# Value products of the last four sample sequences moved behind the first tile's u gathers

**Profile.** One profiled execution on the slowest core, in us unless ns is written; L12 is line 12 of the kernel. 1 busy time (PEld: TensorE's weight loads), 2 busy tenths in 40 slices (PEclk: granted clock), 3 DMA queues, 4 the chain that ended last, 5 costly groups with the idle time before them and its releaser, 6 DMA issues.

```text
span 4320.4 us, 47441 instructions
## 1 busy us (share of the span) xinstructions
PE 2864.8 (66%) x16977; PEld 1791.7 (41%) x16977; DVE 2477.1 (57%) x5662; ACT 632.6 (15%) x1258; POOL 2418.4 (56%) x2485
## 2 busy tenths in 40 slices
PE   6999888698884767758876676757444455333354
PEld 4767555477774434426544354525111122000010
DVE  3558354213878499957644584675466467567411
ACT  3223343101211134411101011000000000000000
POOL 1000034321554677767667676676776677777675
PEclk8999989798897888979888788878566656665656
DMA  6543499985997999999999999999999999999999
GB/s 248 203 165 127 135 360 364 378 331 200 383 386 277 415 397 369 360 414 421 421 414 420 420 409 407 420 418 419 392 409 399 400 415 413 411 420 420 363 417 355
DMA packets 459142, 1565.22 MB, mean 362 GB/s; under 512 B 50486, under 2 KB 99863, under 8 KB 436860
## 3 DMA queue, kind: packets, MB, share of 16 engines
q0 software_dynamic: 351376, 1271.99, 74.3%
q1 hardware_dynamic: 104652, 269.22, 16.3%
q10 hardware_dynamic: 2880, 20.97, 1.3%
HBM read 1514.97 MB, written 47.14 MB: 362 GB/s over the span
## 4 chain that ended last, share of the span: by engine, by line
POOL 29%; DMA 20%; PE 17%; issue 12%; DVE 9%; POOLq 1%; ACT 1%; SPq 0%; DVEq 0%; ACTq 0%
DMA v_rows<-in_peer_v,expertsT 14%; POOL u_rows L1028 13%; POOL v_rows L1041 12%; PE ps_bank L1225 6%; PE ps_y L1395 5%; POOL v_rows_extra L1041 3%; DVE u_rows L2119 3%; DMA u_rows<-in_peer_u,experts 3%; DMA v_rows<-in_cache_v 2%; PE ps_bank L1231 2%; DMA v_rows_extra<-in_peer_v,expertsT 1%; DVE neg_max L1662 1%; PE ps_y L1353 1%; PE ps_bank L1144 0%; PE ps_y L1331 0%
## 5 line engine op out<-in xcount | busy, mean ns | idle before, releaser
L2119 DVE CUSTOM_DVE_ANT_0 u_rows<-u_rows,h_rows 128x1024 f32<-128x1024 f32 x1056 | 1292.3, 1225 | 1111.5 <-DMA u_rows<-in_peer_u,experts 939.0
L1028 POOL DMA_INDIRECT u_rows<-in_peer_u,experts x1024 | 1086.6, 1061 | 463.0 <-issue 286.6
L1395 PE MATMUL ps_y<-v_rows,w_columns 128*32 128x512 f32 x3552 | 660.6, 880 | 923.5 <-DMA v_rows<-in_peer_v,expertsT 882.4
L1041 POOL DMA_INDIRECT v_rows<-in_peer_v,expertsT x888 | 941.1, 1060 | 493.0 <-PE ps_y L1395 249.0
L1395 PEld LDWEIGHTS ps_y<-v_rows,w_columns 128*32 128x32 f32 x3552 | 133.4, 139 | 1308.2 <-issue 1305.4
L1225 PE MATMUL ps_bank<-weights,turned_a 128*128 128x256 f32 (+1 forms) x2688 | 614.6, 389 | 16.9 <-DVE u_then_b L1763 8.5
L1225 PEld LDWEIGHTS ps_bank<-weights,turned_a 128*128 128x128 f32 (+1 forms) x2688 | 509.0, 191 | 155.6 <-issue 77.3
L1231 PE MATMUL ps_bank<-turned_a,weights 128*128 128x256 f32 (+1 forms) x1280 | 271.4, 372 | 0.9 <-ACT turned_a L1419 0.9
L1395 PE MATMUL ps_y<-v_rows_extra,w_columns 128*32 128x512 f32 x672 | 144.1, 1005 | 188.1 <-DMA v_rows_extra<-in_peer_v,expertsT 187.3
L237 POOL DMA_DIRECT2D w_in_buf<-in_w_in x13 | 11.6, 891 | 440.3 <-DVE w_in_low L416 440.3
L1231 PEld LDWEIGHTS ps_bank<-turned_a,weights 128*128 128x128 f32 x1280 | 233.0, 202 | 59.4 <-issue 33.7
(11 more groups left out here) (288 smaller groups left out, 3547.3 us busy)
## 6 DMA issues: line engine op xcount, KB each, us to landing
u_rows<-in_cache_kT POOLq DMA_DIRECT2D x128, 512.0 KB, 6.4
v_rows<-in_cache_v POOLq DMA_DIRECT2D x128, 512.0 KB, 6.3
weights<-in_w_gates SPq DMA_DIRECT2D x48, 1024.0 KB, 8.3
weights<-in_peer_w_q SPq DMA_DIRECT2D x40, 1024.0 KB, 7.7
w_in_buf<-in_w_in POOLq DMA_DIRECT2D x14, 2048.0 KB, 8.9
weights<-in_w_att_out SPq DMA_DIRECT2D x20, 1024.0 KB, 8.2
weights<-in_w_gm_out SPq DMA_DIRECT2D x20, 1024.0 KB, 8.2
weights<-in_w_out SPq DMA_DIRECT2D x20, 1024.0 KB, 8.2
```

Source lines behind the costliest of these rows:

```text
L1028: pool.indirect_dma_start(ur[:, slot, :], None, g.peer_u, bass.IndirectOffsetOnAxis(ap=col, axis=0)).then_inc(s_ur[slot], 16)
L1041: pool.indirect_dma_start((vx if other else vr)[:, slot, :], None, g.peer_v, bass.IndirectOffsetOnAxis(ap=idxT[:, t % 3, k:k + 1], axis=0) ...
L1395: last = nc.tensor.matmul(ps_y[32 * j:32 * (j + 1), b:b + CB], wcol[:, base:base + 32], (vx if four[j][0] else vr)[:, four[j][1], b:b + CB ...
L2119: nc.vector.tensor_tensor_reduce(ur[:, slot, :], ur[:, slot, :], hrow[:, t % 2, :], 1.0, 0.0, ALU.mult, ALU.add, a[:, s:s + 1]).then_inc(s ...
```

**Old kernel.**

| what | value |
|---|---|
| median of 3 runs | 4336.41 us |
| lowest, highest | 4332.21, 4340.12 us |
| span of the profiled execution | 4320.4 us |
| PE busy | 2864.8 us (66%) |
| VectorE (DVE) busy | 2477.1 us (57%) |
| GpSimd (POOL) busy | 2418.4 us (56%) |
| moved by DMA | 1565.22 MB, mean 362 GB/s |
| cache key pages issued | 128, from 535.0 to 915.7 us |
| cache value pages issued | 128, from 545.2 to 1024.2 us |
| first u gather in the chain of waits | 1085.45 us |

**Task.**

```python
def diff_attend(q, k, v, q_pos, k_pos, lam):
    s = jnp.einsum('bqhmd,bkhmd->bhmqk', q, k, preferred_element_type=jnp.float32) * (ATT_DH ** -0.5)
    s = jnp.where(k_pos[None, :] <= q_pos[:, None], s, -jnp.inf)
    p = jax.nn.softmax(s, axis=-1)
    a = p[:, :, 0] - lam * p[:, :, 1]
    return jnp.einsum('bhqk,bkhe->bqhe', a.astype(v.dtype), v)

def attend_sample(q, k, v, lam):
    pk = cache_k[l][page_table].reshape(DB, past_len, ATT_HEADS, 2, ATT_DH)
    pv = cache_v[l][page_table].reshape(DB, past_len, ATT_HEADS, ATT_VD)
    k_all = jnp.concatenate([pk, k], axis=1)
    v_all = jnp.concatenate([pv, v], axis=1)
    return diff_attend(q, k_all, v_all, pos_s, k_pos_s, lam)

# in peer(), for each token: 8 heads x 16 experts out of 16384
    a = jnp.einsum('td,thkd->thk', xb, u_tab[idx], preferred_element_type=jnp.float32)
    wgt = (g * jax.nn.gelu(a, approximate=False)).astype(xb.dtype)
    return jnp.einsum('thk,thkd->td', wgt, v_tab[idx])
```

**Modification.** The value products (`so`) of sequences 4 to 7 leave the front. They become steps `sval` of the background, one for each of the first 16 ticks of tile 0. Their page loads stand among tile 0's u gathers on GpSimd. `SATT_STEPS` falls from 44 to 37. The new values, the results and the probabilities of the last two sequences get other buffers, the zeroing of `wcol` comes later, and so does the first load of `xy`.

```diff
-SATT_STEPS = 4 * NSEQ + 12
+SVAL_FROM = 4
+SATT_STEPS = 4 * NSEQ + 5
+SVAL_STEPS = 4 * (NSEQ - SVAL_FROM) + 1
...
-            (every("mix", 4), 168, 220))
+            (every("mix", 4), 168, 220),
+            (every("sval", 0), 0, SVAL_STEPS))
...
+        saT_columns = wcol[:, 0:AT].rearrange("p (b n c) -> p b n c", b=2, c=32)
+        def saT(s):
+            return saT_pages[:, s % 2] if s < NSEQ - 2 else saT_columns[:, s % 2]
-        sprob, vnew = prob_sample, hrow[0:NDEC, 0, :]
-        sao = hrow[:, 1, 0:2 * QB].rearrange("p (b n) -> p b n", b=2)
+        sprob, vnew = prob_sample, xy[0:NDEC, :]
+        sao = yg[:, 0:2 * QB].rearrange("p (b n) -> p b n", b=2)
...
                     if (kind, k) == ("mix", 33):
-                        filled(sp, ("so", 4 * NSEQ - 1))
-                        for b in range(2):
-                            sp.wait_ge(s_sst2[b], 16 * H * NSEQ // 2)
                         load_h2(0)
                         load_h2(1)
-                        sp.dma_start(xy[:], g.x2[0:P, :]).then_inc(s_x, 16)
...
+                        if t == 1 and tick == 0:
+                            filled(sp, ("so", 4 * NSEQ - 1))
+                            sp.dma_start(xy[:], g.x2[0:P, :]).then_inc(s_x, 16)
...
                     if n == 0:
+                        filled(pool, ("ss", 4 * NSEQ - 1))
                         pool.wait_ge(s_fh, FH_EXPERTS)
...
-                nc.gpsimd.memset(wcol[:], 0.0).then_inc(s_zero, 1)
...
+                def after_values(y):
+                    for n in range(4 * y + VP, 4 * y + VP + 4):
+                        if n < NSEQ * NPAGES:
+                            v_page(n)
+                    if y % 4 == 3 and y // 4 + 1 < NSEQ:
+                        new_values(y // 4 + 1)
...
+                def behind_first_tile(i):
+                    y = 4 * SVAL_FROM + (i - 8) // 4
+                    if i % 4 == 0 and 4 * SVAL_FROM + SBANKS <= y < 4 * NSEQ:
+                        after_values(y)
+                    if i >= 28 and (i - 28) % 16 == 0 and SVAL_FROM + (i - 28) // 16 < NSEQ:
+                        store_sample(SVAL_FROM + (i - 28) // 16)
+                    if i == 100:
+                        filled(pool, ("so", 4 * NSEQ - 1))
+                        nc.gpsimd.memset(wcol[:], 0.0).then_inc(s_zero, 1)
                 for k in range(SATT_STEPS):
                     satt(k)
-                filled(pool, ("so", 4 * NSEQ - 1))
-                for b in range(2):
-                    pool.wait_ge(s_sst2[b], 16 * H * NSEQ // 2)
+                for y in range(4 * SVAL_FROM, 4 * SVAL_FROM + SBANKS):
+                    after_values(y)
                 for t in range(TILES + 1):
...
                             u_rows(t, i * nu // P)
+                        if t == 0:
+                            behind_first_tile(i)
...
+                def sval(p, k):
+                    if k < SVAL_STEPS - 1:
+                        sample_values(4 * SVAL_FROM + k)
...
+                def sval(p, k, quarter):
+                    if quarter == 0 and 1 <= k:
+                        add_values(4 * SVAL_FROM + k - 1)
```

More of the change, by code:

```diff
@@ L521 @@
 ESTEP = list(range(2, 18))
-SATT_STEPS = 4 * NSEQ + 12
+SVAL_FROM = 4
+SATT_STEPS = 4 * NSEQ + 5
+SVAL_STEPS = 4 * (NSEQ - SVAL_FROM) + 1
 def every(kind, p):
-    n = {"att": lambda: att_steps(p), "mix": lambda: MIX_STEPS + (EARLY_STEPS if p in FUSED else 0), "satt": lambda: SATT_STEPS}[kind]()
+    n = {"att": lambda: att_steps(p), "mix": lambda: MIX_STEPS + (EARLY_STEPS if p in FUSED else 0), "satt": lambda: SATT_STEPS, "sval": lambda: SVAL_STEPS}[kind]()
     return [(kind, p, k) for k in range(n)]
@@ L636, in units @@
                 out += [("sa", (k - 8) // 4), ("sb", (k - 8) // 4)]
-            if 0 <= k - 9 < 4 * NSEQ:
+            if 0 <= k - 9 < 4 * SVAL_FROM:
                 out += [("so", k - 9)]
+        if kind == "sval" and k < SVAL_STEPS - 1:
+            out += [("so", 4 * SVAL_FROM + k)]
         return out
@@ L642, in tail_phase @@
         for key in units(*step):
-            if step[0] == "satt":
+            if step[0] in ("satt", "sval"):
                 n = len(place) - main
@@ L748, in tail_phase @@
         AT = 2 * (NPAGES + 1) * 32
-        saT = spare[:, 0:AT].rearrange("p (b n c) -> p b n c", b=2, c=32)
+        saT_pages = spare[:, 0:AT].rearrange("p (b n c) -> p b n c", b=2, c=32)
+        saT_columns = wcol[:, 0:AT].rearrange("p (b n c) -> p b n c", b=2, c=32)
+        def saT(s):
+            return saT_pages[:, s % 2] if s < NSEQ - 2 else saT_columns[:, s % 2]
         qkT = spare[:, AT:AT + 2 * H * NS].rearrange("p (n h t) -> p n h t", n=2, h=H)
-        sprob, vnew = prob_sample, hrow[0:NDEC, 0, :]
-        sao = hrow[:, 1, 0:2 * QB].rearrange("p (b n) -> p b n", b=2)
+        sprob, vnew = prob_sample, xy[0:NDEC, :]
+        sao = yg[:, 0:2 * QB].rearrange("p (b n) -> p b n", b=2)
         X = B[:].rearrange("p k c -> p (k c)").rearrange("p (i n) -> p i n", i=2)
@@ L952, in mix @@
                             sp.dma_start(at(g.h2, t), M[0:r, i, :]).then_inc(s_xst, 16)
-                background = {"att": att, "mix": mix}
+                background = {"att": att, "mix": mix, "sval": lambda p, k: None}
                 def load_h2(f):
@@ L1083, in satt @@
                                 k_pair(n)
[L1084 to L1096, removed]
+                    if 0 <= k - 10 < 4 * SVAL_FROM:
+                        after_values(k - 10)
@@ new lines, in satt, with store_sample @@
+                    if k >= 14 and (k - 14) % 4 == 0 and (k - 14) // 4 < SVAL_FROM:
+                        store_sample((k - 14) // 4)
+                def after_values(y):
[4 more added lines that the diff above has]
+                        new_values(y // 4 + 1)
+                def store_sample(s):
+                    taken(pool, ("so", 4 * s + 3))
+                    for h in range(H):
+                        row = 32 * (h % 4) + h * NDEC
+                        pool.dma_start(g.att[NP + s * NDEC:NP + (s + 1) * NDEC, h * VD:(h + 1) * VD],
+                                     sao[row:row + NDEC, s % 2, (h // 4) * VD:(h // 4 + 1) * VD]).then_inc(s_sst2[s % 2], 16)
@@ L1336, in satt @@
                         fills(last, ("sb", s))
[L1337 to L1362, removed]
@@ L1363, in _, with sample_values @@
-                background = {"att": att, "mix": mix, "satt": satt}
+                    if 0 <= k - 9 < 4 * SVAL_FROM:
+                        sample_values(k - 9)
+                def sample_values(y):
+                    s = y // 4
+                    if y % 4 == 0:
+                        taken(pe, ("sa", s))
+                        taken(pe, ("sb", s))
+                    dst = open_bank(pe, ("so", y))
+                    last_part = y % 4 == 3
+                    for hh in range(2):
+                        c = hh * VD
+                        for u in range(4):
+                            n = 4 * y + u
+                            if hh == 0:
+                                pe.wait_ge(s_svp[n % VP], 16 * (n // VP + 1))
+                            for j in range(4):
+                                h = 4 * hh + j
+                                last = nc.tensor.matmul(dst[32 * j:32 * (j + 1), c:c + VD], saT(s)[:, n % NPAGES, :],
+                                                        svr[:, n % VP, h * VD:(h + 1) * VD], start=u == 0, stop=u == 3 and not last_part)
+                        if last_part:
+                            if hh == 0:
+                                pe.wait_ge(s_vn, 16 * (s + 1))
+                            for j in range(4):
+                                h = 4 * hh + j
+                                last = nc.tensor.matmul(dst[32 * j:32 * (j + 1), c:c + VD], saT(s)[0:NDEC, NPAGES, :],
+                                                        vnew[:, h * VD:(h + 1) * VD], start=False, stop=True)
+                    fills(last, ("so", y))
@@ L1364, in _ @@
+                def sval(p, k):
+                    if k < SVAL_STEPS - 1:
+                        sample_values(4 * SVAL_FROM + k)
+                background = {"att": att, "mix": mix, "satt": satt, "sval": sval}
                 for kind, p, k in FRONT:
@@ L1397, in add_rows @@
                     last.then_inc(s_v, GP4)
-                for b in range(SBANKS):
-                    taken(pe, last_in[b])
                 for t in range(TILES + 1):
@@ L1405, in _ @@
                         if t == 0 and tick == 20:
+                            for b in range(SBANKS):
+                                taken(pe, last_in[b])
                             turn_experts(0)
@@ L1575, in satt @@
                         filled(act, ("sa", s))
-                        if s >= 2:
+                        if 2 <= s < NSEQ - 2:
                             filled(act, ("so", 4 * (s - 2) + 3))
```

(22 more changed lines are left out.)

**Effect.** Run time went up by 0.6%.

The change made the kernel slower: 4360.01 us (median of 4 runs, 4355.09 to 4368.7) against 4336.0 us before, ratio 1.006, 95% interval 1.0044 to 1.0075, so 24 us. Tile 1's first v gather starts at 1385.8 us before and 1413.6 us after, 27.8 us later, which is the timed difference within 4 us. The change therefore acts before tile 1, and the rest of the difference between the two spans lies within what executions differ by.

The account below looks back on a forecast made before the run. It took full DMA engines (first attention), nearly full PE (beside mix 0) and both (tile 0) as limits. 65 us saved less 49 given back left 16, less a few for coupling: 4323 us, range 4285 to 4362.

Parts of the forecast that it names:

- the coupling: Tile 0: gathers newly tied to value steps, expected to take a few us off the 16 us gained.
- The front's saving: Front: 30 MB of value pages and 16 value steps leave; 80 us of transfers at 378 GB/s, put at 65 saved.
- Twelve pages cost about nothing: Gap where the first experts are picked, DMA 0.32 busy: twelve moved pages fit there, though the first gather awaits three value steps.
- Tile 0 gives back 49 us: First half of tile 0's u gathers: 46 pages, 24 MB, cost 57 us less some 8 us of slack; value steps overlap.
- The page rate of 421 GB/s: Tile 0: DMA rate at which the 24 MB of moved pages were priced, giving 57 us.
- The gain named at the end: Whole change: the real gain is the expert-picking gap filled and pages read at the higher rate.
- The rival of the prediction: Tile 0: gathers and value steps hold each other, 13 rounds cost 4 us extra each; about 4370 us; chance of slower 0.24.

**Why the prediction was wrong.**

The prediction was 4323 us, 13 us faster, with a range of 4285 to 4362: 65 us saved in the front, 49 us given back in tile 0, and a few for the coupling. Measured were 4360 us, 24 us slower: just inside the range, but on the other side of the kernel before.

**The main cause.** Part of the moved value pages had been read in DMA time that nothing else used, and in tile 0 there is no such time. Beside mix 0 TensorE was busy 212 of 230 us and waited only 17 us for value pages, with the DMA engines idle a quarter of the time (share 0.74). In tile 0 they were full (0.97). The change took 13.5 MB out of the time beside mix 0, which got 27 us shorter, 20 of them TensorE's own work, and whose DMA share fell to 0.64. Another 18 MB came out of the first attention, where the share is 0.97 before and after; they saved 42 us there, and at the 386 GB/s of tile 0 they are 47 us (an estimate). The way from the end of mix 0 to the end of the last value step grew by 96 us: all 33 MB at 386 GB/s are 85 us of it (an estimate), and idle DMA time grew by 10. All the DMA time left idle up to that end grew from 74 to 96 us, while the end moved from 1230.0 to 1257.4 us.

Waits that can be avoided are part of this, and the rest remains without them. With the pages of the gap put behind the first eight gathers and the last scores moved ahead, the gathers started right behind mix 0, TensorE no longer waited for a bank, and DMA was full from there on (share 1.01). The kernel was still slower than before, ratio 1.0029 (1.0012 to 1.0045). There the first gather went out 59 us earlier than before the change, near the saving forecast, but the stretch from it to the last value step was 70 us longer, not 49, and 79 us of DMA time lay idle beside mix 0, against 60 before.

**The front's saving, 65 us.** TensorE's end of mix 0 did come 69 us earlier (54 to 69 in seven traces with the same front). But the step failed in what it was booked on: tile 0 starts with its first gather, and that came only 22 us earlier (1058.1 against 1080.4 us). VectorE's selection, which had run beside the last query products, had to wait for the sample attention's last probabilities. These now come last in the front, so the experts came 25 us after mix 0's end and not with it. This is the term that turned the sign: 22 us saved, not 65. With both waits taken away the first gather did come 59 us earlier, but then tile 0 gave back 70 us, so the saving was not kept there either.

**"Twelve pages cost about nothing."** Wrong: they cost 20 us. GpSimd issues each group of four only when a value step is filled, and this held the first gather from 1037.7 to 1058.1 us. It was not a cost that goes away alone. With those pages behind the first eight gathers the first gather went out 1 us after the experts, and the time stayed at ratio 1.0054, since the pages then lengthened the stretch in tile 0 from 199 to 209 us. Only together with the earlier selection was it worth 13 us.

**Tile 0 gives back 49 us.** From the first gather to the last value step the stretch took 199.3 us where the matching one had taken 149.6: 50 us, as forecast. The reason given, bytes with TensorE's steps beside them, holds in the main but was read too simply. With 21 of the 24 MB left out the stretch was 178 us and the kernel 20 us faster. With the value steps' matmuls halved and all pages kept it was 191 us, with DMA at share 1.01. So bytes set it first, at about 190 us. Close under them is TensorE's order of mix 1 products, value steps and their pages, at 172 to 178 us. About 18 us of that are a wait that the prediction did not have: the fourth moved step waited for a bank (an accumulator) that VectorE empties only after its first dot products, which stood behind the held gathers. The page rate of 421 GB/s was too high: the stretch moved 386 GB/s.

**The gain named at the end, a gap filled and a higher rate.** Neither came. The gap was filled at the price of holding the gathers, and the stretch with pages ran at 386 to 404 GB/s.

**The rival of the prediction** had GpSimd holding gathers through all of tile 0 for a loss of 100 us. GpSimd did stop waiting for free slots (56.1 us of waits before, 1.2 after). But with the page issues moved to SyncE the stretch was 201 us and the ratio 1.0088, no better than with GpSimd's (199 us, 1.0060), so its issue work was not the limit.

What stays open is how the 50 us of tile 0 divide exactly. The two limits overlap, and taking one away uncovers the other, so the 21 us measured without most of the bytes and the 9 us with halved matmuls don't add up to 50. The wait for a bank was in both, and it was not taken away by itself. A run with thin pages, halved steps and early gathers together was not made.

**What to carry to other kernels.**

Before moving transfers later, write for each stretch its length times one minus the DMA share. Work that rides in idle DMA time beside a TensorE-bound stretch is nearly free, and it gets a price wherever the share is near 1. Book a saving on the instruction that starts the next stage, not on the end of the busiest engine: look at every wait in front of that instruction, above all those on work that the new order has made last. When steps are spread evenly over a schedule, shortening their list also moves its last member.

**What was not expected of the hardware.**

A page of 0.5 MB landed 6.3 us after its issue in the median before the change. After it, the 46 pages in tile 0 took 9.1 us (5.3 to 13.2) behind gathers that fill the DMA engines. Cut to an eighth of their bytes they took 4.8 us (2.0 to 8.6), in a stretch at DMA share 0.87 and not 0.99: half of the time went with the bytes, and half stayed. The u gathers themselves, 0.524 MB each, took 12.1 us in tile 0 before the change (4.1 to 17.8) and 9.2 us after it. The Trainium skill's page "DMA: Bandwidth & Descriptors", section "Anatomy of one DMA — SWDGE (gpsimd) path", gives 2.0 us plus the bytes at 436 GB/s for one transfer, an estimate of 3.2 us for a page. The fastest page of the trace before took 3.7 us, and the median in tile 0 was nearly three times the estimate.

GpSimd issues a gather every 1.24 us when it waits for nothing (0.94 us busy and 0.30 us between). At 0.524 MB each that is 423 GB/s, just what the DMA engines moved at their fullest (421 GB/s). By the rate alone the two limits can't be told apart. GpSimd's waits for a free slot say more (56.1 us before the change), and where these are gone, as after it, it takes a run with the issues on another engine.
